# Reordering the work of one expert step: weight loads, slot lists and the copy of the down product

### What is the reference?

```python
def hier_moe(h, w_group, w_router, w1, w3, w2):      # 16 experts, each token goes to 2 of them
    ...
    gates = jnp.sum(jax.nn.one_hot(eid, N_EXPERTS, dtype=jnp.float32) * w[..., None], axis=1)
    a = jnp.einsum('td,edf->tef', t, w1)              # 1024 -> 256, per expert
    u = jnp.einsum('td,edf->tef', t, w3)
    hid = jax.nn.silu(a) * u * gates[:, :, None].astype(t.dtype)
    y = jnp.einsum('tef,efd->td', hid, w2)            # 256 -> 1024
```

### Which lines change?

Four things are reordered, and nothing is added or removed. SyncE asks for up(e) ahead of down(e-2), where it asked for up(e) ahead of down(e-1): each down block goes one up load further back. ScalarE makes result(e-1) the last thing of a step, behind turned(e) and the high weights of expert e+2. VectorE makes the one-hot lists of a later pair behind rows(e+1). TensorE takes their products behind down(e-1), just ahead of turn_h(e).

```diff
                 for e in range(SLOTS, NE):
                     sp.wait_ge(e_up, e - SLOTS + 1 + NE * L)
                     load_up(L, e)
-                    load_down(L, e - 1)
+                    if e >= 4:
+                        load_down(L, e - 2)
+                load_down(L, NE - 2)
                 load_down(L, NE - 1)
...
                     if e + 1 < NE:
                         rows(e + 1)
-                    if e >= 1:
-                        result(e - 1)
                     turned(e)
                     if e + 2 < NE:
                         up_high_part(L, e + 2)
+                    if e >= 1:
+                        result(e - 1)
...
                     if e + 1 < NE:
                         up_low_part(L, e + 1)
-                    if soon is not None:
-                        hot_pair(L, soon)
                     hidden_of(e)
                     if e + 1 < NE:
                         rows(e + 1)
                     if soon is not None:
+                        hot_pair(L, soon)
                         row_numbers(L, soon, 0)
...
                     up(e)
+                    if e + 1 < NE:
+                        turn(e + 1)
+                    if e >= 1:
+                        down(e - 1)
                     if soon is not None:
                         pe.wait_ge(r_idxi, soon // 2 + NE // 2 * L)
                         slot_tokens(L, soon, 0)
                         slot_tokens(L, soon + 1, 2)
-                    if e + 1 < NE:
-                        turn(e + 1)
-                    if e >= 1:
-                        down(e - 1)
                     turn_h(e)
```

### Where does the old version spend its time?

The page is one execution under the profiler, slowest core; times in us unless marked ns, Lnnn a source line. Parts: engine busy times, 40 slices in busy tenths (PEclk is TensorE's granted clock), DMA queues, the critical chain, the costliest instruction groups (busy, mean ns, idle before and its releaser), DMA issues.

```text
span 1063.5 us, 10402 instructions
## 1 busy us (share of the span) xinstructions
PE 856.0 (80%) x3928; PEld 618.2 (58%) x3928; DVE 549.7 (52%) x764; ACT 475.2 (45%) x696; POOL 247.0 (23%) x160
## 2 busy tenths in 40 slices
PE   4899976798788888894499998756897488889980
PEld 4666644586566666571377895533685355667650
DVE  1768888423465556542600006886424665555625
ACT  4446656523235455554412226654423244446531
POOL 2523334310202111112624430022310201112111
PEclk8999987999889899997599999875999698989995
DMA  7222521025237788968125231000017257779826
GB/s 267 79 80 87 213 94 63 21 107 210 97 120 283 280 297 309 345 256 318 31 79 198 83 111 44 1 1 1 21 40 275 67 215 277 287 285 345 340 103 238
DMA packets 35667, 174.58 MB, mean 164 GB/s; under 512 B 8320, under 2 KB 10016, under 8 KB 19360
## 3 DMA queue, kind: packets, MB, share of 16 engines
q1 hardware_dynamic: 23600, 152.10, 38.5%
q0 software_dynamic: 9984, 19.13, 5.0%
q10 hardware_dynamic: 2032, 2.67, 0.8%
HBM read 164.82 MB, written 24.25 MB: 178 GB/s over the span
## 4 chain that ended last, share of the span: by engine, by line
PE 53%; DVE 23%; DMA 8%; ACT 7%; issue 6%; POOL 3%; SPq 1%; DVEq 0%; ACTq 0%; POOLq 0%; PEldq 0%
PE ps L1420 27%; PE ps L1673 11%; PE ps L1601 8%; DVE expw_low L1019 3%; PE ps L1635 3%; DMA expw<-in_experts 3%; DMA ring<-in_units 2%; DVE xs_all L1090 2%; DVE small L1118 1%; DMA arena<-expert_rows 1%; DVE xs_all L1197 1%; DVE small L1330 1%; PE ps L1432 1%; ACT arena_low L636 1%; ACT ring_high L636 1%
## 5 line engine op out<-in xcount | busy, mean ns | idle before, releaser
L478 POOL TENSOR_TENSOR ring_low<-ring,ring_high 128x2048 fp32r<-128x2048 f32 (+1 forms) x27 | 117.9, 4369 | 185.3 <-ACT ring_high L656 185.3
L1420 PE MATMUL ps<-expw,memT 128*128 128x512 f32 x256 | 125.2, 636 | 2.5 <-ACT memT L874 2.5
L1420 PE MATMUL ps<-expw_low,ring_high 128*96 128x512 f32 (+1 forms) x256 | 105.9, 414 | 11.9 <-issue 8.0
L516 POOL DMA_INDIRECT expert_rows<-arena,small x32 | 32.0, 999 | 330.2 <-ACT arena L881 330.2
L1019 DVE TENSOR_TENSOR expw_low<-expw,arena_low 128x2048 fp32r<-128x2048 f32 x24 | 59.7, 2521 | 89.3 <-ACT arena_low L636 89.3
L1420 PE MATMUL ps<-hnT_low,ring_high 128*96 128x512 f32 (+1 forms) x256 | 101.1, 395 | 0.0
L1420 PE MATMUL ps<-expw_low,ring_low 128*96 128x512 f32 (+1 forms) x256 | 101.0, 395 | 0.0
L656 ACT ACTIVATE ring_high<-ring 128x2048 fp32r<-128x2048 f32 (+1 forms) x27 | 48.0, 1781 | 81.5 <-DMA ring<-in_units 80.1
L1673 PE MATMUL ps<-ring_high,arena_low 128*128 128x512 f32 x240 | 80.6, 404 | 4.4 <-DVE arena_low L1228 3.4
L1420 PEld LDWEIGHTS ps<-expw,memT 128*128 128x128 f32 x256 | 50.8, 209 | 55.1 <-issue 54.9
L1673 PE MATMUL ps<-arena_low 128*128 128x512 f32 x192 | 65.5, 413 | 9.9 <-DVE arena_low L1228 8.6
(11 more groups left out here) (239 smaller groups left out, 1840.8 us busy)
## 6 DMA issues: line engine op xcount, KB each, us to landing
expw<-in_experts SPq DMA_DIRECT2D x76, 1024.0 KB, 7.7
ring<-in_units SPq DMA_DIRECT2D x31, 1024.0 KB, 4.8
ring<-in_experts SPq DMA_DIRECT2D x20, 1024.0 KB, 11.0
arena<-expert_rows SPq DMA_DIRECT2D x16, 512.0 KB, 7.6
xs_rows<-xs_all SPq DMA_DIRECT2D x8, 512.0 KB, 9.1
h<-in_x SPq DMA_DIRECT2D x4, 512.0 KB, 10.2
out<-xs_all SPq DMA_DIRECT2D x4, 512.0 KB, 2.6
bias_rows<-hnT ACTq DMA_DIRECT2D x6, 192.0 KB, 2.7
```

The lines of the kernel that those rows point to most:

```text
L478: pool.tensor_tensor(part(ring_lo, n), part(ring, n), part(ring_hi, n).bitcast(F32), ALU.subtract).then_inc(unit_lo, 1)
L516: pool.indirect_dma_start(y_d, bass.IndirectOffsetOnAxis(ap=dsti[:, e:e + 1], axis=0), ysb[e % 2], None, bounds_check=2 * T - 1, oob_is_er ...
L1420: ins = mm(dst, lhsT, rhs, start=(k == 0), stop=(k == len(pairs) - 1))
```

### What were the times without the change?

| What | Value |
|---|---|
| Median of 3 runs | 1061.28 us (1060.24 to 1061.83) |
| Profiled execution | 1065.22 us, span 1063.5 us |
| TensorE matmul busy | 856.0 us, 80% of the span |
| VectorE / ScalarE / GpSimd busy | 549.7 / 475.2 / 247.0 us |
| Mean granted TensorE clock | 0.896 of full speed |
| Chain that ended last | TensorE 53%, VectorE 23%, DMA 8%, ScalarE 7% |
| DMA over the span | 174.58 MB, 164 GB/s |

### What happened to the run time?

Run time went down by 3.5%.

| | Before | After |
|---|---|---|
| Median | 1060.77 us, 4 runs (1060.24 to 1061.83) | 1023.34 us, 4 runs (1020.70 to 1028.32) |
| Profiled execution | 1065.22 us, span 1063.5 | 1023.45 us, span 1021.7 |

The ratio is 0.9651, with a 95% interval of 0.9614 to 0.9689: 3.5% faster. The medians are 37.4 us apart and the two profiled executions 41.8 us. The forecast of 1024.3 us was 1.0 us too high by the median, and 4.8 us too high by its own basis, the profiled execution (1028.2 for 1023.45).

A forecast was written before the change was run, and what follows sets the result against it. TensorE's waits for VectorE's one-hot lists, and the slow clock behind them, were taken as the bound, with late loads second. 46.0 - 3.6 - 0.4 - 5.0 = 37.0 us off the 1061.28 us median gave 1024.3 us, range 1018 to 1037.

The forecast's parts named there:

- Slot steps, 10.55 us: Steps with slot lists: with products behind down and lists behind rows, each takes 10.55 us, against 16.4 for step 4.
- the result copy's 0.7 us a step: ScalarE and VectorE: with the result copy last, the weight copies come 0.7 us sooner in each step.
- 13 steps, 132.2 us if no load is late: Loop from U(2), the start of up(2), to U(15): four steps of 10.55 us and nine of 10.0, 132.2 us together.
- The difference taken from it, 46.0 us: Gain of the 13 steps over the old loops: 22.6 us in layer 0 and 23.4 in layer 1.
- Step 0, 1.8 us a layer: Step 0: no down product covers the lists; 1.6 us later plus 0.2 for slow clock, 3.6 us in all.
- Last step, 0.2 us: Last step: down(15) waits for the copy of product 14, now behind turned; 0.2 us later, 0.4 us in all.
- Late loads, 5.0 us: Weight loads in the loops: the queue falls behind and TensorE waits 2.5 us a layer, 5.0 us in all.
- rival 1: Loops: no load is late, as 347 GB/s or more and 9 us in hand suffice; 1019.3 us, chance 0.20.
- Rival 2: Loops: loads bound them at 12.3 us an expert, each layer losing 8 us; 1035.3 us, to 1045, chance 0.23.
- That the reordering wouldn't free TensorE: Slot steps: another operand holds turn or down, so only some 10 us are gained; 1051 us, chance 0.03.
- The ring of result copy, high weights and loads: Loop: a late load delays result copy, down product and next loads in turn; slower than before above about 13.8 us, chance 0.03.

### Why was the prediction right, and where it wasn't?

**The account of the gain.** The loops lost 43.1 us. The waits of the slot products were 12.1 us in each layer: 24.2 us. The clock behind them was 15.05 us, by the slot steps of the kernel with TensorE kept busy. The late loads were 6.2 us, by the trace with the loads alone. Against that, steps 0 and 1 grew by 0.9 and 1.2 us. 24.2 + 15.05 + 6.2 - 2.1 = 43.3 us; step 4 of layer 1, 0.35 us longer than the other slot steps, is the main part of the rest. The result copy has no term of its own here: without it the slot steps would be 11.25 us, so it carries 5.6 us of the first two.

**Slot steps, 10.55 us.** Measured 10.53 to 10.55 in seven of eight, and 10.89 in the other. The chain over VectorE was right to the tenth, and so was the result copy's 0.7 us a step, which its undoing confirms.

**13 steps, 132.2 us if no load is late.** Measured 132.2 and 132.6 from U(2) to U(15). The difference taken from it, 46.0 us, was 45.2: the windows of rows 6 are 0.2 us longer in each layer than U(2) to U(15), and layer 1 took 0.4 us more than 132.2.

**Step 0, 1.8 us a layer.** Measured 1.38 and 1.25 in step 0, of which step 1 gave back 0.48 in layer 0: 0.9 and 1.2 us. The mechanism was right, the term 0.6 to 0.9 us a layer too large in this execution. I had added slow clock in up(1), and here step 1 became no slower. In the third trace of the changed kernel it did: step 1 of layer 0 took 12.4 us at a clock of 0.79, and steps 0 and 1 together were 1.5 us longer than before.

**Last step, 0.2 us.** From U(15) to down(15) it took 10.63 us and takes 10.81, behind a wait for the result copy: 0.2.

**Late loads, 5.0 us: wrong.** This is the term that failed. None of it is there: no engine waited for weights in either loop, where some 2.5 us were to show at experts 12 to 14. I had taken 11.6 us as the service time of an expert from 322 GB/s over steps 8 to 11. But that stretch had a DMA share of 0.88, so it measured what the loop had asked for and not what the queue can serve. The rows of the run with 4.27 MB a step put the service time of 3.74 MB at 9.7 to 10.6 us. Against 10.2 us a step the queue falls behind by 0.4 us a step at most and not by 1.4, and the time in hand covers it: that was rival 1, to which I had given 0.20. Rival 2, with 12.3 us, is further off. By the limit for one core that "DMA: Bandwidth & Descriptors" of the Trainium skill gives in its Specifications, some 358 GB/s, an expert's bytes would take 10.5 us, an estimate that was nearer than my choice. The traces of this kernel don't show it as a ceiling: 352 and 361 GB/s over stretches of 59 and 57 us, but 376 and 387 GB/s over 19 and 20 us, and 389 in single steps of the changed kernel. That the up loads gain by being asked for sooner was rightly seen; the kernel with the loads in the old order shows what it is worth, 7.3 us in the loops.

**Why the number was still close.** The sum was 37.0 us, and the loops and the profiled executions give 43.1 and 41.8 us. The medians differ by 37.4. The profiled execution of before lay 3.9 us above its median, and I subtracted a difference measured on it from the median. Two errors of 5 and 4 us cancelled, which was luck: without the term for late loads the sum is 42.0 us, close to the 41.8 of the profiled executions, but I would have said 1019.3 us, and been 4 us too low. What set the profiled execution of before apart stays open. The clock isn't seen to be it: its mean granted clock was 0.896, and the 31 other executions of before beside the experiments have 0.888 to 0.901 at 1058.1 to 1064.8 us.

**The other rivals.** That the reordering wouldn't free TensorE is refuted by every slot step. The ring of result copy, high weights and loads exists, but it was not seen to hold: with 14% more bytes it was the down block, whose load stood behind the added wait, that came late, by up to 1.9 us at a time, and the kernel was still 1.5% faster than before.

### What carries over to other kernels?

A short wait in the middle of the busiest engine's list is worth looking at twice: read the operations behind it at both granted clocks, since here the wait of 3 us cost up to 3 us again. In a loop with a fixed number of buffers, ask for each load as soon as its own buffer is free, and put no other load's wait ahead of it. And a transfer rate read from a stretch whose DMA share is below one may be a demand and not a limit. Adding bytes until the loop slows down looks for the limit, but the added loads should bring no wait of their own: here they did, and the limit is known only within 10%.

### What did the runs show of the hardware?

- Filling a wait of 2.75 us with 24 useless transposes kept the granted clock of the step at 1.00, where it was 0.79, and made the kernel 13.4 us faster.
- Whether a wait of 2.75 us lowers the clock differs from one to the next: of eight equal waits in one execution, seven were followed by a slow turn and down and one wasn't (13.58 us for 15.1 to 16.6). A second execution, with the loads reordered, had the same seven and the same one. With waits of 2.03 us six of eight slot steps were slow (14.3 to 14.6 us, for 12.9 in the other two).
- The core's DMA moved 376 and 387 GB/s over 19 and 20 us at a share of 0.97, 352 and 361 GB/s over 59 and 57 us at 0.93 and 0.95, and 389 GB/s over one step of 10.1 us; in the old order it moved 347 GB/s while an engine waited for a load.
- Step 1 of layer 1 took 10.0 us at a clock of 1.00 in some traces and 11.4 to 12.4 us at 0.80 to 0.87 in others, behind the same pause of TensorE in step 0: behind one of 3.06 us 10.0 in the changed kernel and 12.3 with the result copy in its old place, behind one of 1.68 us 10.0 in the kernel before and 11.45 with step 0 in the old order. No run here explains which it is.
